# Holding 24 in place of 16 second-side expert keys dense in a PEER decoder block on eight Trainium2 cores

## The edit

`HOT` goes from 16 to 24: 24 keys are held dense, in 12 slots of u rows and 12 of v rows. Four of the u slots are gathered ahead of the first picks in place of two; in the ring's order they stand behind pick 7. The v slots stand behind picks 95, 97, ..., 117 in place of 103, ..., 117. The 32 spread batches are placed at four to three picks in place of one to a pick, in groups of 16 tokens in place of 32 and with 2 row buffers in place of 4. The slots of the ring that lie over query weights are put in another order, with the query that each waits for in a table. All that is sized by `HOT` (the test for hot picks, the one-hot matrices, the dense weights) grows with it.

```diff
-HOT = 16
+HOT = 24
 PER_SLOT = 2
 HOT_SLOTS = HOT // PER_SLOT
 RING = 15
 NORM_AT = 105
-UP_AFTER = (7, 7, 13, 19, 23, 29, 33, 39)
-DOWN_AFTER = tuple(k | 1 for k in range(103, 103 + 2 * HOT_SLOTS, 2))
+UP_AFTER = (7, 7, 7, 7, 13, 17, 21, 25, 29, 33, 37, 41)
+UP_FIRST = 4
+DOWN_AFTER = tuple(k | 1 for k in range(95, 95 + 2 * HOT_SLOTS, 2))
...
-BATCH, GROUP = 4, 32
+BATCH, GROUP = 4, 16
 BATCHES, GROUPS, PER_GROUP = P // BATCH, P // GROUP, GROUP // BATCH
-ROW_BUFS = 4
+ROW_BUFS = 2
...
+QUERY_BEFORE = {5: 3, 6: 4, 7: 5, 10: 1, 11: 2, 12: 6, 13: 7, 14: 8}
+
+
 def spread_after(b):
 
-    return SPREAD_FROM + 1 * b // 1
+    return SPREAD_FROM + 3 * b // 4
...
-        slots = [ada_slot[3], early[:, 3 * SLOT:4 * SLOT], *out_slot[0:2], spare[:, :], *ada_slot[0:3], *out_slot[2:4], *in_slot]
+        slots = [ada_slot[3], early[:, 3 * SLOT:4 * SLOT], *out_slot[0:2], spare[:, :], ada_slot[2], *in_slot[0:2], *out_slot[2:4], *ada_slot[0:2], *in_slot[2:5]]
...
-                elif turn < 8:
-                    pool.wait_ge(q_done, turn - 4)
                 elif turn < RING:
-                    pool.wait_ge(q_done, turn - 6)
+                    pool.wait_ge(q_done, QUERY_BEFORE[turn])
                 else:
                     pool.wait_ge(slot_free, turn - RING + 1)
                 return turn % RING
...
             gather_hot(TURN[UP, 0], 0, up_u)
             gather_hot(TURN[UP, 1], 1, up_u)
             root(0)
+            for n in range(2, UP_FIRST):
+                gather_hot(TURN[UP, n], n, up_u)
             for turn, (what, n) in enumerate(ORDER):
-                if what == UP and n < 2:
+                if what == UP and n < UP_FIRST:
                     continue
```

## The computation

```python
def peer_ffn(h, w_pq, peer_k1, peer_k2, peer_u, peer_v):
    q = (h @ w_pq).reshape(B, S, PEER_HEADS, 2, PEER_HALF)
    s1 = jnp.einsum('bshc,kc->bshk', q[..., 0, :], peer_k1)
    s2 = jnp.einsum('bshc,kc->bshk', q[..., 1, :], peer_k2)
    v1, i1 = lax.top_k(s1, PEER_TOPK)
    v2, i2 = lax.top_k(s2, PEER_TOPK)
    comb = (v1[..., :, None] + v2[..., None, :]).reshape(B, S, PEER_HEADS, PEER_TOPK * PEER_TOPK)
    vals, flat = lax.top_k(comb, PEER_TOPK)
    e = (jnp.take_along_axis(i1, flat // PEER_TOPK, axis=-1) * PEER_N_KEYS
         + jnp.take_along_axis(i2, flat % PEER_TOPK, axis=-1))
    g = jax.nn.softmax(vals, axis=-1)
    # per chunk of 128 tokens, with es = e and gs = g of the chunk:
    hid = jnp.einsum('td,tkd->tk', xc, peer_u[ec])
    act = jax.nn.gelu(hid, approximate=False) * gc
    return jnp.einsum('tk,tkd->td', act, peer_v[ec])
```

## Where the time went without the edit

| | us |
|---|---|
| median of 3 runs (lowest to highest) | 544.38 (542.5 to 545.64) |
| the profiled execution | 546.09 |
| its span on the slowest core (core 1) | 544.3 |
| spans of the eight cores | 526.8 to 544.3 |
| TensorE matmul busy | 415.1 (76%) |
| VectorE busy | 364.6 (67%) |
| GpSimd busy | 206.6 (38%) |
| ScalarE busy | 174.6 (32%) |

### One profiled run, no edit

How to read it: one execution, slowest core, us unless ns; L and a number is a source line. 1 busy time by engine, 2 the same in 40 slices (tenths; PEclk the granted TensorE clock), 3 DMA queues, 4 the chain that set the end, 5 groups by cost and what they waited for, 6 DMA issues and landing times.

```text
span 544.3 us, 6948 instructions; the slowest of 8 cores (526.8 to 544.3 us)
## 1 busy us (share of the span) xinstructions
PE 415.1 (76%) x2329; PEld 229.1 (42%) x2329; DVE 364.6 (67%) x1087; ACT 174.6 (32%) x510; POOL 206.6 (38%) x178
## 2 busy tenths in 40 slices
PE   2539986959977947758566479889999888798672
PEld 1336553439944624426251116445466422232120
DVE  4751677885689894969698996859764573223375
ACT  1100270102164534534624273323422153121240
POOL 6000000030738573535533245434533388855001
PEclk9999998979989997979996779888855699779897
DMA  7999999999799999999999999999998899999951
GB/s 230 338 329 326 336 345 332 323 304 313 241 333 336 333 343 302 304 343 337 344 326 313 346 336 343 341 319 338 335 340 304 285 222 311 304 334 320 313 203 39
DMA packets 30531, 168.26 MB, mean 309 GB/s; under 512 B 7757, under 2 KB 8141, under 8 KB 12956
## 3 DMA queue, kind: packets, MB, share of 16 engines
q0 software_dynamic: 23280, 122.00, 68.3%
q1 hardware_dynamic: 7056, 45.70, 24.7%
q10 hardware_dynamic: 160, 0.13, 0.1%
HBM read 196.31 MB, written 0.52 MB: 362 GB/s over the span
## 4 chain that ended last, share of the span: by engine, by line
DMA 33%; PE 29%; DVE 14%; issue 13%; POOL 5%; ACT 4%; POOLq 0%; SPq 0%; DVEq 0%; ACTq 0%
DMA w_in_then_mix_then_wpq<-in_uv_dram,expert_u 10%; PE ps L779 8%; DMA w_ada_pieces<-in_w_ada_dram 8%; PE ps L742 6%; DMA w_out_then_wpq<-in_uv_dram,expert_u 6%; DMA w_ada_pieces<-in_uv_dram,expert_u 6%; PE ps L835 5%; DMA spare<-in_uv_dram,expert_u 3%; PE ps L643 3%; PE ps L699 3%; DVE z L1124 2%; DVE early L956 2%; PE ps L864 2%; DVE w_in_then_mix_then_wpq L1159 1%; DVE w_ada_pieces L1159 1%
## 5 line engine op out<-in xcount | busy, mean ns | idle before, releaser
L779 PE MATMUL ps<-w_ada_pieces,diag 64*64 64x512 f32 x280 | 62.2, 762 | 34.9 <-ACT diag L418 34.9
L509 ACT ACTIVATE act_u<-hid 128x1 f32<-128x1 f32 x128 | 25.7, 201 | 180.6 <-DVE w_in_then_mix_then_wpq L1159 69.7
L395 POOL DMA_INDIRECT w_ada_pieces<-in_uv_dram,expert_u x36 | 42.7, 1187 | 78.4 <-PE ps L779 40.8
L395 POOL DMA_INDIRECT w_in_then_mix_then_wpq<-in_uv_dram,expert_u x40 | 54.1, 1352 | 46.4 <-PE ps L779 20.8
L779 PE MATMUL ps<-w_in_then_mix_then_wpq,diag 64*64 64x512 f32 x304 | 49.5, 679 | 21.7 <-ACT diag L418 21.7
L779 PE MATMUL ps<-w_out_then_wpq,diag 64*64 64x512 f32 x240 | 54.5, 734 | 11.8 <-ACT diag L418 11.8
L395 POOL DMA_INDIRECT w_out_then_wpq<-in_uv_dram,expert_u x32 | 34.9, 1091 | 40.8 <-PE ps L779 28.3
L380 POOL DMA_INDIRECT w_out_then_wpq<-in_uv_dram,up_u x8 | 9.0, 1123 | 100.0 <-DVE hot_row L1036 98.1
L956 DVE SCALAR_TENSOR_TENSOR early<-w_ada_pieces,c_act,early 128x1024 f32<-128x1024 f32 x33 | 42.4, 1284 | 6.3 <-DMA w_ada_pieces<-in_w_ada_dram 5.2
L835 PEld LDWEIGHTS ps<-early 128*128 128x128 f32 x256 | 38.7, 237 | 17.1 <-issue 12.7
L779 PEld LDWEIGHTS ps<-w_ada_pieces,diag 64*64 64x64 f32 x280 | 15.1, 162 | 62.3 <-ACT diag L418 46.3
(11 more groups left out here) (255 smaller groups left out, 815.8 us busy)
## 6 DMA issues: line engine op xcount, KB each, us to landing
w_ada_pieces<-in_w_ada_dram SPq DMA_DIRECT2D x22, 1024.0 KB, 10.8
w_in_then_mix_then_wpq<-in_w_pq_dram SPq DMA_DIRECT2D x5, 1024.0 KB, 22.3
w_out_then_wpq<-in_w_out_dram SPq DMA_DIRECT2D x2, 2048.0 KB, 33.7
w_in_then_mix_then_wpq<-in_w_qkv_dram SPq DMA_DIRECT2D x4, 768.0 KB, 17.2
w_ada_pieces<-in_w_pq_dram SPq DMA_DIRECT2D x3, 1024.0 KB, 7.4
w_in_then_mix_then_wpq<-in_w_pin_dram SPq DMA_DIRECT2D x1, 2048.0 KB, 25.1
early<-in_xT_dram SPq DMA_DIRECT2D x1, 1024.0 KB, 13.2
w_out_then_wpq<-in_w_ada_dram SPq DMA_DIRECT2D x1, 1024.0 KB, 11.0
```

The lines of the kernel that those rows point to most:

```text
L395: pool.indirect_dma_start(slots[slot], None, d["uv"], bass.IndirectOffsetOnAxis(ap=expert_u[:, k:k + 1], axis=0), bounds_check=KEYS * KEYS ...
L509: nc.scalar.activation(act_u[:, k:k + 1], hid[:, k:k + 1], ACT.Gelu).then_inc(gelu_done, 1)
L779: last = mm(bank(4 + 2 * c + half)[home, :], tile_diag[rows_r, (k + c) % 8, :], slot[rows_r, D + half * NB:D + (half + 1) * NB], start=(k ...
```

## A guess before measuring

From about 130 us on the gathers were taken to bound the kernel, DMA share 0.97 or more in nearly every window. From 544.4 us, 10 for fewer bytes and 3 for the filled hole came off, 6 for TensorE work went on: 537 us, range 526 to 551.

## Measured

The edit cost 5.6% of the run time.

| | before | after |
|---|---|---|
| median, us | 544.39 | 574.02 |
| lowest to highest, us | 541.24 to 546.3 | 570.66 to 579.17 |
| the profiled execution, us | 546.09 | 571.42 |
| its span on the slowest core (core 1 in both), us | 544.3 | 569.6 |
| spans of the eight cores, us | 526.8 to 544.3 | 556.0 to 569.6 |

The ratio is 1.0556, with a 95% interval of 1.0504 to 1.0607: the change makes the kernel slower by 5.6%. Over the whole span the granted clock hardly differs between the two programs: its median over the cores of a die was 0.887 and 0.903 before and is 0.887 and 0.893 after.

A forecast was written before the change was run, and what follows sets the result against it.

The forecast's parts named there:

- 3 to 4 MB less, some 10 us: Gathers: eight more keys skip 11.2 MB of picks against 4.2 MB u rows and 3 to 4 MB v rows; 10 us less.
- The hole at 130 to 150 us: Before the change, DMA share 0.84, 265 GB/s; two more early u slots fill part, 4 us at most, 3 taken.
- fall where TensorE is busy 11 to 15 of 20 us, and should hide: Half again of 31.0 us (hidden) and of an estimated 17 us turning, added on TensorE; no time charged.
- There the hole after the spread grows, and the row stage may lose clock: I take 6 us: Where TensorE is full: v rows (14.8 us more TensorE work) and denser spread cost 6 us.
- The rival it named: Picks 60 to 118: TensorE at half clock sets the pace, stretch loses 20 us, 552 us; slower overall given 0.27.

## Looking back

### Why the prediction was wrong

The forecast was 537 us, 526 to 551, with 544.4 - 10 - 3 + 6 as its sum (bytes saved, a hole filled, a stage made longer); the kernel took 574.0 us, and slower had been given 0.27.

**The main cause.** The largest part of the loss, 14.9 us of 25.2 at the last pick (mean over the cores), lies between pick 57, where the spread of the hot weights begins, and pick 98. It comes of two parts of the change together: the spread batches packed four to three picks, and two row buffers in place of four. With both (and the earlier v slots and smaller groups of tokens) put into the kernel before, and its 16 keys kept, the same stretch takes 127.7 us (128.3 in the change, 113.3 before) and the kernel 559.3 us. With two buffers and the smaller groups alone the kernel takes 541.5 us, no slower than before; with the denser spread and the earlier v slots alone 550.7 us. With four row buffers given back to the change, the stretch takes 110.1 us and the kernel 561.6 us (median of six runs, the fastest 555.4). The way it works stands in the trace: VectorE waits for TensorE's last batch before it writes the next row matrix (32.6 us in all on one core, 9.3 us before), the next pick's dot product stands behind that in VectorE's order, TensorE pauses for its diagonal, and slots come free too late for the gathers: 195 GB/s from 370 to 390 us, where 341 GB/s ran before. It takes TensorE's part too: with every second spread matmul left out the stretch takes 113.1 us.

**"3 to 4 MB less, some 10 us": right in the bytes, wrong in the time.** The queue of the gathers moved 118.57 MB in place of 122.00. But up to pick 57 both kernels moved 61.3 MB a core from 130 us on, as the new keys' u rows took what the skipped picks saved; the saving, 5.1 MB or an estimated 15 us at 335 GB/s, fell due between picks 57 and 98. There the DMA was no longer the limit (share 0.77, 0.97 before), and the bytes bought nothing. Even with four row buffers the stretch gains only 3.3 us on the kernel before. The step took it that the gathers go on setting the pace there, and they did not.

**The hole at 130 to 150 us: right in size, but not kept.** Two u slots more ahead of the first picks, worth 3 us, did fill it (265 to 298 GB/s, 0.7 MB or 2 us on one core). On that core 150 to 190 us then ran at 318 and 295 GB/s, against 337 and 332 before, so that the gain was gone by 190 us. The four slots stand behind pick 7 in a row; from 176 to 197 us TensorE does little but turn and multiply the rows of eight keys, with hardly a slot freed, and 190 to 210 us runs at 202 GB/s, 8 us short at 335 GB/s. With the slots spaced out this hole went (328 GB/s) and the kernel took 582.6 us, so filling it is no gain by itself.

**The u rows' matmuls "fall where TensorE is busy 11 to 15 of 20 us, and should hide": wrong, a term put at nothing.** Pick 57 comes 4.9 us later on average, and by three executions with this front against four with 16 keys 7.4 us, at nearly the same bytes (61.1 to 62.1 MB a core). The busy share was read too low for the first of these rows: on one core TensorE was busy 17.2 of 20 us at 170 to 190 us before. Which wait makes the loss was not isolated.

**"There the hole after the spread grows, and the row stage may lose clock: I take 6 us": the step that failed most.** The direction was right, and the size was not: 14.9 us between picks 57 and 98 and 5.3 us behind them, and the first of these came on top of 15 us of bytes saved. The mechanism given, TensorE full with its own work, is only a part of it. The prediction has no term for the two row buffers, though they stand in the diff. The profile of the kernel before held a sign: VectorE already waited 9.3 us for row buffers when there were four of them. The rival it named (TensorE at half clock sets the pace from pick 60 to 118, 552 us) had the place right and fell short by 22 us, as it had neither the loop nor the loss ahead of pick 57.

**Behind pick 98** 5.3 us more, with four row buffers 5.0. The DMA is nearly full there in both kernels (mean share 0.91), and 28.6 MB a core move in place of 26.8, 5.5 us at 335 GB/s: the bytes account for it. The 6 us of the sum would have held this part alone.

What stays open: some 15 us between the 559.3 us of 16 keys with denser spread, earlier v slots and two buffers and the 574.0 us of the change. By the stages of one execution each, 5.9 us lie before pick 57 and 2.6 us behind pick 98, and the profiled spans (557.1 and 569.6 us) lie closer than the timed medians. They belong to the eight more keys with their order of slots, and the two were not tried apart.

### What to carry to other kernels

A buffer count that is harmless and a schedule that is cheap when each changes alone (541.5 and 550.7 us, 542.9 before) can close a loop through three engines when both change (559.3 us, all with 16 keys). Before packing work of one engine closer, count how far the engine that feeds it may run ahead, and look for a wait on those buffers in the trace of before, however short. In a kernel bound by gathers through a ring, ask of every added piece of work not whether its engine has idle time on average, but whether it stands between two slot releases; bytes saved are worth nothing while the DMA has nothing to fetch, so ask in which stage they are saved and what sets the pace there. And where space makes one buffer smaller, look for other space first: two row matrices fitted into a tile that was idle in that stretch, and gave 12 us back (574.0 to 561.6 us).

### What the runs showed of the hardware

Here a pause of TensorE cost more than its length. In the chain of the kernel after, eight spread matmuls just ahead of the pause that began at 391.7 us took 0.82 us and sixteen behind it 1.90 us, much the same pace, but the pair of picks between, the first work behind the pause, took 3.30 us, and the pair at 399.75 us, with no pause before it, 1.88 us (a line of the same chain: "399.75 1.88 PE ps L784 x16"). With half of the spread matmuls every window from 350 to 410 us shows 3.6 us idle and a granted clock of 0.83, between the levels of 1.2 and 2.4 GHz; cut into windows of 5 us it is 1.00 and 0.66 in turn, so the engine went from one level to the other and back within each window. The Trainium skill ("TensorE: Matmul & The Clock Gate", What's actually happening) says that the throttled state is the default, and that activity releases it. The trace agrees with that behind these pauses. It is not the whole of it: before the change the windows from 390 to 430 us have TensorE busy for 20.00 of 20 us, with spread matmuls of 16 columns among them, at a granted clock of 0.52 and 0.50. No run here tells what in that stretch brought the clock down, and the measurement stands.
